# A two-block transformer kernel: sums of squares later and partly off GpSimd, first attention scores earlier, values of two heads into one bank

## What was changed

Five things. (1) The matmuls that sum the first norm's squares, and the root behind them, move from behind the first group of four units to behind the second, and the small loads (tables, biases, `lru_w`) from ahead of the fifth unit to ahead of the ninth. (2) In every norm over 2048 columns GpSimd adds seven pieces of squares, and the eighth goes to TensorE directly by `sums(1, False)`. (3) The scores of the first group of heads, their biases, maxima and exponentials are taken ahead of and between the compressing units; the second compressing product uses bank 1 in place of 5. (4) Values are multiplied for two heads at once, by turns, the even head into partitions 0 to 63 and the odd one into 64 to 127 of bank 7, which ScalarE empties with one copy. (5) Turned probabilities have four buffers in place of two.

```diff
--- before.py
+++ after.py
@@ -394,7 +394,8 @@
             return half_of(v, i)[:, (REP * g + i) // 2, :]
 
         def turned_of(hd):
-            return cut(mix1, attn + 6144 + 1024 * (hd % 2), 1024)
+
+            return (cut(mix1, attn + 6144, 1024), cut(mix1, attn + 7168, 1024), flat(xs[:, :, :]), flat(half[:, :, :]))[hd % 4]
 
         def by_bank(v):
             return v.rearrange("p (a b) s -> p a b s", b=2)
@@ -521,10 +522,11 @@
 
             def sums_of_added(norm):
 
-                summed[0] += 8
-                t.wait_ge(sq_added, 7 * (norm + 1))
+                summed[0] += 7
+                t.wait_ge(sq_added, 6 * (norm + 1))
                 mm(psum[:, 7, 0:SEQ], ones, sq_total[:, 0:SEQ], True, False)
-                mm(psum[:, 7, 0:SEQ], ones, sq_total[:, SEQ:2 * SEQ], False, True).then_inc(sq_summed, 1)
+                mm(psum[:, 7, 0:SEQ], ones, sq_total[:, SEQ:2 * SEQ], False, False)
+                sums(1, False)
 
             def gemm_wide(g, x, x_at=None, besides=(), squares=False):
 
@@ -624,7 +626,7 @@
 
             for i, g in enumerate(g_u):
                 gemm(g, x2, AT_N1 if i == 0 else None)
-                if i == 0:
+                if i == 1:
                     t.wait_ge(params_in, 16)
                     sums_of_added(0)
...
@@ -686,10 +688,26 @@
                 pass
             gemm_small(n_gates, 3 * NH, 5, 1)
 
+            def score(g, w):
+                keys_, turn_ = (k_sel, k_win)[w], 2 * g + w
+                if turn_:
+                    t.wait_ge(biased0, turn_)
+                for i in range(REP):
+                    made = mm(s0[:, i // 2, i % 2, :], head(q, g, i)[:, 0:P], half_of(keys_, i)[:, g, 0:P], True, True)
+                made.then_inc(scored0, 1)
+                if turn_:
+                    t.wait_ge(biased1, turn_)
+                for i in range(REP):
+                    made = mm(s1[:, i // 2, i % 2, :], head(q, g, i)[:, P:SEQ], half_of(keys_, i)[:, g, :], True, True)
+                made.then_inc(scored1, 1)
+
             t.wait_ge(windows_made, 4 * 2)
             t.wait_ge(gates_made, 1)
+            for past in g_q:
+                t.wait_ge(*evicted(past))
             for w, blk in enumerate(blocks):
-                b = 6 - w
+                score(0, w)
+                b = (6, 1)[w]
                 for f in range(2):
                     for c in range(2):
                         n = n_cmp[w][f][c]
@@ -706,7 +724,7 @@
             t.wait_ge(hid_made, 2)
             for g in range(NKV):
                 for f in range(2):
-                    made = mm(psum[0:NCMP, 5, 128 + 64 * g:192 + 64 * g], hids[1][:, f, g * NCMP:(g + 1) * NCMP],
+                    made = mm(psum[0:NCMP, 1, 128 + 64 * g:192 + 64 * g], hids[1][:, f, g * NCMP:(g + 1) * NCMP],
                               w2_cmp[:, 1, f, :], f == 0, f == 1)
             made.then_inc(compress_mm, 1)
 
@@ -718,8 +736,6 @@
                         if g == 0:
                             t.wait_ge(compressed, 2)
                             t.wait_ge(mean_made, 2)
-                            for past in g_q:
-                                t.wait_ge(*evicted(past))
                         if heads_out[0]:
                             t.wait_ge(attn_y, heads_out[0])
...
@@ -759,27 +762,29 @@
                     tr(psum[0:NCMP, b, 3 * P:4 * P], pc[:, w, i, :]).then_inc(turned0 if w == 0 else turned1, 1)
 
             def weigh_values(g, i):
+
                 hd = REP * g + i
-                turned = turned_of(hd)
+                if hd % 2 == 0:
+                    return
                 t.wait_ge(turn_out_act, hd + 1)
                 t.wait_ge(turn_out_dve, hd + 1)
                 t.wait_ge(cmp_biased, min(g + 2, NKV))
-                if hd:
-                    t.wait_ge(attn_y, hd)
-                o = psum[0:HEAD, 7, 0:SEQ]
-                late = psum[0:HEAD, 7, P:SEQ]
+                if hd > 1:
+                    t.wait_ge(attn_y, hd // 2)
                 d = slice(g * HEAD, (g + 1) * HEAD)
+                both_heads = [(turned_of(hd - 1 + j), psum[HEAD * j:HEAD * j + HEAD, 7, 0:SEQ]) for j in range(2)]
                 for w, values in enumerate((v_sel, v_win)):
-                    mm(o, values[:, 0, d], turned[:, 384 * w:384 * w + 256], w == 0, False)
-                    mm(late, values[:, 1, d], turned[:, 384 * w + 256:384 * w + 384], False, False)
-                mm(o, vc[:, g, :], turned[0:NCMP, 768:1024], False, True).then_inc(pv_mm, 1)
-                heads_out[0] = hd + 1
+                    for turned, o in both_heads:
+                        mm(o, values[:, 0, d], turned[:, 384 * w:384 * w + 256], w == 0, False)
+                    for turned, o in both_heads:
+                        mm(o[:, P:SEQ], values[:, 1, d], turned[:, 384 * w + 256:384 * w + 384], False, False)
+                for turned, o in both_heads:
+                    made = mm(o, vc[:, g, :], turned[0:NCMP, 768:1024], False, True)
+                made.then_inc(pv_mm, 1)
+                heads_out[0] = hd // 2 + 1
 
             def attention():
                 score_compressed(0)
-                score(0, 0)
-                yield
-                score(0, 1)
                 yield
                 yield
                 turn_head(0, 0)
@@ -805,7 +810,7 @@
             for i, g in enumerate(g_out1):
                 gemm(g, x2, AT_NSA if i == 0 else None)
                 if i == 0:
-                    t.wait_ge(attn_y, NH)
+                    t.wait_ge(attn_y, NH // 2)
                     sums(4)
             t.wait_ge(mean_made, 3)
             sums_of_added(1)
@@ -1197,12 +1202,18 @@
                     ahead(1 - SPLITS)
                 if i == 6:
                     ahead(2 - SPLITS)
-            for i, g in enumerate(g_u):
-                pass_units(g)
-                if i == 0:
-                    root(1, D)
-                v.wait_ge(*end_of(g))
-                times_rstd(u_pad[:, 2 * i:2 * i + 2, 3:], two(whole(g))).then_inc(*up(gemm_dve))
+            def evict_input(i):
+                v.wait_ge(*end_of(g_u[i]))
...
@@ -1301,12 +1312,35 @@
             small_copy(n_gates, 3 * NH, 5, rstd)
             v.wait_ge(*evicted(g_kv[3]))
             scaled_split(y[:, 0:8, :], x2, "gnorm_lru", 8, rstd_lru)
+            def add_bias(g, w):
+                p0, p1, pc, st = buffers(g)
+                hs = slice(REP * g, REP * g + REP)
+                turn_ = 2 * g + w
+                if turn_ == 0:
+                    v.wait_ge(bias_in, 16 * 16)
+                v.wait_ge(scored0, turn_ + 1)
+                v.tensor_tensor(by_bank(p0[w]), s0, by_bank(bias[:, hs, P:SEQ]), ALU.add).then_inc(*up(biased0))
+                v.wait_ge(scored1, turn_ + 1)
+                v.tensor_tensor(by_bank(p1[w]), s1, by_bank(bias[:, hs, :]), ALU.add).then_inc(*up(biased1))
+
+            def take_max(g, w):
+                p0, p1, pc, st = buffers(g)
+                mx = st[:, 16 + 16 * w:24 + 16 * w]
+                v.wait_ge(*mine.now)
+                v.tensor_reduce(mx[:, 0:4], p0[w], AX.X, ALU.max)
+                v.tensor_reduce(mx[:, 4:8], p1[w], AX.X, ALU.max).then_inc(*up())
+                v.wait_ge(*mine.now)
+                v.tensor_scalar(mx, mx, -1.0, None, ALU.mult).then_inc(*up(neg_max))
+
+            for w in range(2):
+                add_bias(0, w)
+                take_max(0, w)
             v.wait_ge(compress_mm, 1)
             for low in range(2):
                 made = v.tensor_copy(kc[HEAD * low:HEAD * low + HEAD], psum[0:HEAD, 6, 128:188])
             made.then_inc(*up(compressed))
             v.wait_ge(compress_mm, 2)
-            v.tensor_copy(vc.rearrange("p g d -> p (g d)"), psum[0:NCMP, 5, 128:384]).then_inc(*up(compressed))
+            v.tensor_copy(vc.rearrange("p g d -> p (g d)"), psum[0:NCMP, 1, 128:384]).then_inc(*up(compressed))
             for row in n_cmp:
                 for pair_ in row:
...
@@ -1391,8 +1405,8 @@
                 hd = REP * g + i
                 turned = turned_of(hd)
                 v.wait_ge(turned1, hd + 1)
-                if hd >= 2:
-                    v.wait_ge(pv_mm, hd - 1)
+                if hd >= 4:
+                    v.wait_ge(pv_mm, hd // 2 - 1)
                 v.tensor_copy(turned[:, 384:768], psum[:, 1, 0:384])
                 v.tensor_copy(turned[0:NCMP, 768 + P:768 + 2 * P], psum[0:NCMP, 1, 384:512]).then_inc(*up(turn_out_dve))
 
@@ -1401,14 +1415,9 @@
 
             def attention():
                 shift_compressed(0)
-                add_bias(0, 0)
-                take_max(0, 0)
-                yield
-                add_bias(0, 1)
-                take_max(0, 1)
+                weigh(0, 0)
+                yield
                 weigh_compressed(0)
-                weigh(0, 0)
-                yield
                 weigh(0, 1)
                 yield
                 turn_head(0, 0)
@@ -2009,7 +2018,8 @@
                     summed[0] += 1
```

(62 more changed lines are left out.)

## The program it belongs to

```python
def rms_norm(x, g):
    xf = x.astype(jnp.float32)
    y = xf * lax.rsqrt(jnp.mean(xf * xf, axis=-1, keepdims=True) + NORM_EPS)
    return (y * g.astype(jnp.float32)).astype(x.dtype)
...
    a = rms_norm(h, norm_mix_pre[i])
    z = a @ w_in[i]
...
# nsa_mixer: 16 heads of 64 in 4 groups, one key and value head to a group; 256 tokens
    kc = compress(k_c, pe_k, w1_k, w2_k)     # blocks -> gelu(blk @ w1) @ w2, 15 compressed keys
    vc = compress(v_c, pe_v, w1_v, w2_v)
...
    s_c = jnp.einsum('bsgrd,bngd->bgrsn', q, kc).astype(jnp.float32) * scale + bias_c
...
    o_c = jnp.einsum('bgrsn,bngd->bsgrd', p_c.astype(vc.dtype), vc)
# o_s (selected blocks) and o_w (window) are the same with all 256 keys, each with its softmax
    gt = jax.nn.sigmoid(gates).reshape(B, S, G, R, 3)
    o = gt[..., 0:1] * o_c + gt[..., 1:2] * o_s + gt[..., 2:3] * o_w
```

## Where the time went without the edit

| what | value |
|---|---|
| time, median of 3 runs | 3488.95 us (3482.44 to 3497.74) |
| the profiled execution: its own time, its span | 3490.45 us, 3488.6 us |
| TensorE matmul busy | 3329.6 us (95%) |
| VectorE, ScalarE, GpSimd busy | 2319.2 us (66%), 1611.5 us (46%), 273.0 us (8%) |
| chain that ended last | PE 76%, DVE 16%, ACT 4%, issue 2%, DMA 1% |
| moved by DMA | 653.37 MB, mean 187 GB/s |
| mean granted clock of TensorE | 0.981 |

### Profiler output for the unedited kernel

How to read it: one execution, slowest core, us unless ns; L and a number is a source line. 1 busy time by engine, 2 the same in 40 slices (tenths; PEclk the granted TensorE clock), 3 DMA queues, 4 the chain that set the end, 5 groups by cost and what they waited for, 6 DMA issues and landing times.

```text
span 3488.6 us, 50729 instructions
## 1 busy us (share of the span) xinstructions
PE 3329.6 (95%) x20686; PEld 2954.5 (85%) x20686; DVE 2319.2 (66%) x3157; ACT 1611.5 (46%) x2134; POOL 273.0 (8%) x167
## 2 busy tenths in 40 slices
PE   7998879999999988999889999999999999999998
PEld 7997778888888888888779887888888888888887
DVE  4664557754565457799446799888556566666665
ACT  4553446654444444121444444444445444444444
POOL 1000110000000013466000000000000000000001
PEclk8998989999999999999999999999999999999999
DMA  5553135666555554554335565677677767677664
GB/s 179 169 175 111 61 97 183 220 217 204 189 191 187 187 154 144 181 170 162 115 105 169 174 201 185 208 229 230 220 234 252 240 231 235 235 235 234 228 203 145
DMA packets 216433, 653.37 MB, mean 187 GB/s; under 512 B 37446, under 2 KB 56551, under 8 KB 214119
## 3 DMA queue, kind: packets, MB, share of 16 engines
q1 hardware_dynamic: 199736, 629.02, 55.4%
q10 hardware_dynamic: 16464, 21.11, 1.7%
HBM read 605.80 MB, written 44.24 MB: 186 GB/s over the span
## 4 chain that ended last, share of the span: by engine, by line
PE 76%; DVE 16%; ACT 4%; issue 2%; DMA 1%; POOL 0%; ACTq 0%; SPq 0%; DVEq 0%; POOLq 0%
PE psum L507 76%; DVE w_lo L1072 5%; ACT w_hi L1994 2%; ACT mixers L2197 1%; DVE mixers L1604 1%; DVE xs L1604 1%; DVE mixers L1479 1%; DMA raw<-in_w_in 0%; DVE routing L1479 0%; DVE xs L1479 0%; PE psum L511 0%; DVE mixers L1640 0%; DVE routing L1852 0%; DVE mixers L1109 0%; POOL work L2598 0%
## 5 line engine op out<-in xcount | busy, mean ns | idle before, releaser
L507 PE MATMUL psum<-x,w_hi 128*128 128x512 f32 (+1 forms) x7744 | 2143.4, 348 | 84.8 <-DVE w_lo L1072 35.1
L1072 DVE TENSOR_TENSOR w_lo<-raw,w_hi 128x1024 fp32r<-128x1024 f32 x1010 | 1255.7, 1246 | 955.5 <-ACT w_hi L1994 952.2
L1994 ACT ACTIVATE w_hi<-raw 128x1024 fp32r<-128x1024 f32 x1010 | 1066.1, 1058 | 1388.3 <-PE psum L507 1271.5
L507 PE MATMUL psum<-x,w_lo 128*128 128x256 f32 (+1 forms) x5920 | 1675.1, 283 | 0.0
L507 PEld LDWEIGHTS psum<-x,w_hi 128*128 128x128 f32 x7744 | 1355.2, 192 | 292.2 <-DVE w_lo L1072 40.1
L507 PEld LDWEIGHTS psum<-x,w_lo 128*128 128x128 f32 (+1 forms) x5920 | 1133.0, 191 | 0.6
L507 PE MATMUL psum<-expert_hidden,w_hi 128*128 128x512 f32 x1024 | 361.9, 397 | 0.0
L507 PE MATMUL psum<-mlp_hidden,w_hi 128*128 128x512 f32 x1024 | 361.9, 397 | 0.0
L507 PE MATMUL psum<-mlp_hidden,w_lo 128*128 128x256 f32 x1024 | 288.2, 281 | 0.0
L507 PE MATMUL psum<-expert_hidden,w_lo 128*128 128x256 f32 x1024 | 288.2, 281 | 0.0
L507 PEld LDWEIGHTS psum<-mlp_hidden,w_hi 128*128 128x128 f32 x1024 | 192.2, 188 | 47.6
(11 more groups left out here) (327 smaller groups left out, 2318.0 us busy)
## 6 DMA issues: line engine op xcount, KB each, us to landing
raw<-in_mlp_w SPq DMA_DIRECT2D x256, 512.0 KB, 3.7
raw<-in_peer_u SPq DMA_DIRECT2D x256, 512.0 KB, 4.2
raw<-in_peer_v SPq DMA_DIRECT2D x256, 512.0 KB, 4.0
raw<-in_w_in SPq DMA_DIRECT2D x128, 512.0 KB, 4.2
raw<-in_w_out SPq DMA_DIRECT2D x64, 512.0 KB, 3.8
raw<-in_ple_gate SPq DMA_DIRECT2D x32, 512.0 KB, 4.1
raw<-in_wq SPq DMA_DIRECT2D x32, 512.0 KB, 3.6
scratch_gelu<-expert_gelu SPq DMA_DIRECT2D x64, 256.0 KB, 2.5
```

The costliest lines, as they stand in the source:

```text
L507: return t.matmul(o, l, r, start=start, stop=stop)
L1072: v.tensor_tensor(lo, raw[:, m % SLOTS, 0:units[m][1]], hi.bitcast(F32), ALU.subtract).then_inc(*up(lo_made))
L1994: a.activation(halves_of(m)[0], raw[:, m % SLOTS, 0:units[m][1]], ACT.Copy).then_inc(*up(hi_made))
```

## Forecast, written ahead of the run

TensorE is busy for most of the span, so only its idle time or fewer serial matmuls pay. Savings of 8 + 4.5 + 7 + 5 = 24.5 us give 3464 us, range 3449 to 3480 us.

## Measured

About level: a run takes 0.38% less time than it did.

| | before | after |
|---|---|---|
| median of 5 runs each | 3488.95 us (3482.44 to 3500.47) | 3474.56 us (3472.99 to 3478.2) |
| ratio, 95% interval | | 0.9962 (0.9948 to 0.9976) |
| profiled execution, span | 3488.6 us | 3472.8 us |
| TensorE matmul busy | 3329.6 us | 3312.7 us |

The kernel became 14.4 us faster, 0.4%. The prediction was 3464 us.

What follows compares the result with a forecast made beforehand.

Steps and rivals of the forecast that it cites:

- most likely case: Whole kernel: faster by over 0.5%, chance 0.66; within 0.5% had 0.31 and slower 0.03.
- the start: First norm: with the sums behind eight units TensorE's 9.27 us idle wait goes and weights set the pace; 8 us.
- the pairs of heads: Attention values: two heads overlap in the array's halves, up to 13 us for 16 heads, over half lost again; 5 us.
- the squares: Other norms: one GpSimd add of about 1.7 us less against two matmuls; three long waits at about 1.5 us, 4.5 us.
- the third: First group's biases, maxima and exponentials move beside the compressing units, ending waits at 302 to 320 us; 7 us net.
- The fear that the moved loads would stall the ninth unit: Start: part of the strongest opposite case, with no overlap of halves and late Gelus, at about 3490 us.
- The Gelu: Compressing units: exponentials and more table loads ahead of the Gelus delay the compressed keys by perhaps 4 us.

## Looking back

### Why the prediction held in its range but not in its most likely case

The forecast was 3464 us (3449 to 3480 us) from 3489 us, most likely over 0.5% faster; measured were 3474.56 us, a ratio of 0.9962, or 0.4% faster. Of its four terms the start and the pairs of heads came out near their size and the squares somewhat under it. The one that failed is the third, the earlier scores.

**The main cause of the gain is the start, some 8 of 14.4 us.** With the first norm's sums and root behind eight units of weights and the small loads behind them, and nothing else changed, the kernel took 3476.82 us for 3489.75 us, a ratio of 0.9967 (0.9957 to 0.9977); the whole change has 0.9962 (0.9948 to 0.9976). TensorE had stood idle 9.27 us there, and from 20 to 40 us it was busy 10.57 us at a granted clock of 0.76; now it is 19.06 us at 1.00, that is, at 2.4 GHz throughout. The forecast was 8 us; the part alone is 8.0 us ahead just before the compressing units, the whole change 8.9 us, and five further kernels with the same start 6.4 to 9.8 us. The fear that the moved loads would stall the ninth unit was right in kind, ScalarE waited 6.23 us for it, but TensorE didn't wait, as the sums stood in between. Which of the two moves gives how much was not tried; the rest of this run's 12.9 us lies mostly in a later stretch where nothing had been changed.

**The last squares on TensorE: forecast 4.5 us, seen 1.8 to 3.9 us.** In the two traces the norm behind the attention is 2.1 us shorter and the last one 1.8 us, 3.9 us together. The other kernels put this lower: the stretch with the norm behind the attention took 98.9 us in both kernels without the part and 96.8 to 98.4 us in the six with it, the one with the last norm 6.7 and 7.2 us without and 5.4 us with it. TensorE's waits of 14.5 us for GpSimd's adds outside the start became 6.9 us for ScalarE's squares. No run had this part alone.

**The values of two heads: forecast 5 us, seen some 6 us.** Two heads take the 2.1 us that one took, 20 matmuls in the place of 10, so they overlap, one with its outputs in partitions 0 to 63 and one in 64 to 127. By the Trainium skill, "TensorE: Matmul & The Clock Gate", "Part 3: Packing small matmuls — row/col tiling", matmuls at different tile positions of the array overlap; this trace agrees, with 2.1 us for a pair. Of the 16 us so saved most became waits: with one head at a time TensorE's waits for GpSimd's scaling were 17.4 us, with pairs 27.0 us, while the attention, from the gates' Sigmoid to the last values, was 174.0 and 168.3 us. The prediction had said that over half would be lost again, as TensorE's busy 31.43 us of a group's 35 were not what set the 35; that is right, but it named VectorE and ScalarE. In the order of steps before, TensorE's waits are indeed for ScalarE's evictions (20.0 us over the span, none for the scaling); in the changed order they are for GpSimd's scaling. With that scaling cut from 2.40 to 0.80 us (only 16 of 256 columns scaled, the rest left without divisor and gate) the first two distances between groups were 33.7 and 33.9 us for 36.1 and 35.3 us, and the kernel took 3467.49 us. The cut also shortened VectorE's split beside the scaling from 2.91 to 1.31 us, so it shows that this place of the chain sets the pace and not which of the two does.

**The earlier scores: forecast 7 us gained, measured some 5 us lost.** With the pairs kept and the early scores undone the attention took 163.5 us, with both 168.3 us. The times point the same way (3471.41 and 3474.56 us), but their intervals overlap, so the size rests on the traces. The forecast priced one place well, the 9.7 us wait between 302 and 320 us, which did go (TensorE busy 14.28 of 18 us for 8.29). It priced a second one too low and missed a third:

- *The Gelu.* The exponentials and two table loads of 1.28 us stand ahead of the second Gelu on ScalarE, which works in order. The compressed values came 28.0 us after the gates' Sigmoid and not 20.2 us: 7.8 us later, where 4 us were forecast. With that one set of exponentials moved behind the Gelu it was 21.1 us, and the first turned head came 37.6 us after the Sigmoid in place of 45.2 us. The Trainium skill, "ScalarE: Activation LUTs", "What ACT_TABLE_LOAD costs", has 1283 ns for the load and about 1380 ns more for a drain at each switch; the trace agrees with the first and shows no second part, as the next activation starts 0.01 us after the load.
- *The step.* The list of attention steps, taken by turns with the units of the output product, had become one step shorter, since its scores had gone. With it went a unit of the output product that had run ahead of the first turned head, and each later step met the other unit of a bank's pair. With one empty step put back, the same work took 3466.02 us, a ratio of 0.9935 (0.9923 to 0.9948), and the attention 159.4 us for 168.3. The first turned head came no later for it (45.3 us after the Sigmoid for 45.2 us), so the unit had filled a wait; in the shorter order it ran in the last group, and from that group's first scaling to the last values 27.1 us passed for 22.7 us. Successive groups came 34.5 and 34.3 us apart for 36.1 and 35.3 us; and TensorE's waits for GpSimd in them turned into waits for ScalarE's evictions.

So early scores with the step kept gain 4.1 us against none (159.4 for 163.5 us), and losing the step costs 8.9 us, both by the traces; of the times, 3466.02 us is clear of neither by much (3471.41 us without early scores, its interval overlapping; 3474.56 us in the changed kernel, its interval just touching). What the forecast called a gain of 7 us is -4.8 us, a difference of 11.8 us; the measured time is 10.6 us above the predicted one. The step put back and the exponentials behind the Gelu were not tried together.

Still open is why a group is 1 to 2 us longer in the shorter order of steps. Between GpSimd's second scaling and VectorE's next biases lie 12.4 us there and 11.4 us with the step back, and 17.6 us from these to the next scaling in both. In that place VectorE's split of a unit stands beside GpSimd's scaling and takes 2.91 us for 1.23, and TensorE, after a wait of 7.8 us, works at the low clock (granted 0.50, that is 1.2 GHz, from 412 to 419 us); which of the two makes the difference wasn't tried.

### What to carry to other kernels

When work is interleaved by a list of steps, taking a step out also moves all that stood between the steps: count the units that ran ahead of the first long chain, and whether later steps still meet the same evictions; an empty step can be worth more (here 8.5 us) than the work moved. Work moved up on an engine that runs its program in order delays what it now precedes, so a saving at the old place is priced only together with the first consumer at the new one, table loads included. And a matmul that is halved in time pays only as far as TensorE is what its neighbours wait for: here some 6 of 16 us.

### What the runs showed of the hardware

GpSimd at work slows VectorE: VectorE's split of a unit takes 1.23 us, but started beside GpSimd's scaling it took 2.91 us, while the scaling kept its 2.40 us. With the scaling cut to 0.80 us the same split, started as long after it, took 1.31 us. This line is VectorE's timeline of the changed kernel, where GpSimd's scaling began at 412.17 us:

```profile
412.73 2.91 DVE L1077 TENSOR_TENSOR w_lo<-raw,w_hi 128x1024 fp32r<-128x1024 f32 x1
```

The Trainium skill, "SBUF — State Buffer", "SBUF: two separate sides", says that these two engines share a port, the only place on the engines' side where they contend; the 1.68 us that this split is longer, of the 1.84 us for which the scaling still ran, agree with it.
